# Attention's position tables, requested one head pair earlier and ahead of the weight pieces

**Profiler page.** How to read it: one execution, slowest core, us unless ns; L and a number is a source line. 1 busy time by engine, 2 the same in 40 slices (tenths; PEclk the granted TensorE clock), 3 DMA queues, 4 the chain that set the end, 5 groups by cost and what they waited for, 6 DMA issues and landing times.

```text
span 2929.7 us, 44923 instructions; the slowest of 8 cores (2902.6 to 2929.7 us)
## 1 busy us (share of the span) xinstructions
PE 2557.6 (87%) x15696; PEld 1130.2 (39%) x15696; DVE 1185.6 (40%) x1808; ACT 1068.7 (36%) x1887; POOL 208.6 (7%) x275
## 2 busy tenths in 40 slices
PE   1778778999998977999998788899999898789997
PEld 0323223444443532444443232234444354334443
DVE  0445444532324655423334444453232355642333
ACT  2435445520314345302233544563022424541123
POOL 1001010000000021000000010000000001200000
PEclk9879787999999988999999888899999998999998
DMA  9542233254542311444446222114553231113232
GB/s 196 115 80 37 41 55 66 43 102 89 110 90 44 66 28 33 77 96 94 94 73 124 41 41 41 34 30 87 97 105 72 44 75 33 30 29 58 44 58 87
DMA packets 107594, 202.24 MB, mean 69 GB/s; under 512 B 41904, under 2 KB 52144, under 8 KB 107376
## 3 DMA queue, kind: packets, MB, share of 16 engines
q0 software_dynamic: 76592, 154.23, 31.4%
q1 hardware_dynamic: 30784, 45.14, 4.7%
HBM read 315.02 MB, written 31.46 MB: 118 GB/s over the span
## 4 chain that ended last, share of the span: by engine, by line
PE 76%; DMA 7%; ACT 6%; issue 5%; DVE 5%; DVEq 0%; SPq 0%; ACTq 0%; POOL 0%; POOLq 0%
PE ps L639 44%; PE ps L1270 6%; PE ps L868 6%; DMA scr<-rpbp 3%; PE ps L661 3%; PE ps L825 3%; PE ps L1236 2%; PE ps L918 2%; PE ps L1394 2%; PE ps L963 2%; ACT hTs L617 2%; PE ps L567 1%; PE ps L921 1%; DMA xTs<-xT 1%; PE ps L977 1%
## 5 line engine op out<-in xcount | busy, mean ns | idle before, releaser
L639 PE MATMUL ps<-hTs,ring 128*128 128x512 bf16 x3072 | 687.5, 386 | 42.8 <-ACT hTs L617 41.8
L639 PE MATMUL ps<-big,ring 128*128 128x512 bf16 x3072 | 680.1, 379 | 0.4
L703 ACT ACTIVATE big<-ps 128x512 f32<-128x512 f32 x384 | 229.2, 597 | 801.1 <-PE ps L639 796.1
L639 PEld LDWEIGHTS ps<-hTs,ring 128*128 128x128 bf16 x3072 | 302.3, 99 | 416.1 <-issue 70.7
L705 DVE TENSOR_TENSOR big<-big 128x512 bf16<-128x512 f32 x384 | 266.0, 693 | 448.2 <-ACT big L703 448.2
L639 PEld LDWEIGHTS ps<-big,ring 128*128 128x128 bf16 x3072 | 299.4, 98 | 359.2
L677 DVE SCALAR_TENSOR_TENSOR xTs<-ps,mod,xTs 128x512 f32<-128x512 f32 x240 | 180.1, 751 | 551.1 <-PE ps L639 509.8
L560 ACT ACTIVATE scr<-xTs 128x512 bf16<-128x512 f32 x216 | 133.4, 626 | 409.4 <-DVE xTs L677 306.8
L936 ACT ACTIVATE scr<-scr 128x512 bf16<-128x512 f32 (+7 forms) x384 | 174.3, 500 | 258.8 <-DVE scr L988 125.5
L401 POOL DMA_DIRECT2D ring<-wall x140 | 100.1, 715 | 1896.9 <-PE ps L639 1003.8
L868 PE MATMUL ps<-hTs,ring 128*128 128x512 bf16 x768 | 226.2, 450 | 6.3 <-DVE scr L804 3.4
(11 more groups left out here) (90 smaller groups left out, 1916.5 us busy)
## 6 DMA issues: line engine op xcount, KB each, us to landing
ring<-wall POOLq DMA_DIRECT2D x140, 1024.0 KB, 9.8
vo<-big SPq DMA_DIRECT2D x48, 256.0 KB, 4.5
kTo<-big SPq DMA_DIRECT2D x48, 256.0 KB, 2.0
scr<-big SPq DMA_DIRECT2D x128, 54.0 KB, 3.1
xTs<-xT SPq DMA_DIRECT2D x3, 2048.0 KB, 25.3
yT<-scr SPq DMA_DIRECT2D x24, 256.0 KB, 2.2
scr<-rpbp POOLq DMA_DIRECT2D x32, 136.0 KB, 11.4
big<-ckT POOLq DMA_DIRECT2D x2, 512.0 KB, 7.3
```

The costliest lines, as they stand in the source:

```text
L639: ins = e.matmul(ps[pi][:, :], lhsT=w[:, kc, fc * fw:(fc + 1) * fw], rhs=src[:, kc, t * 512:(t + 1) * 512], start=(kc == 0), stop=(kc == n ...
L703: P.op("act", lambda e: e.activation(out=ta[:, :], in_=ps[pi][:, :], func=AF.Relu), reads=[ps_r[pi]], writes=[ta_r])
```

**Old kernel.**

- time, median of 3 runs: 2930.84 us
- profiled execution, slowest core's span: 2931.26 us, 2929.7 us
- spans of the cores: 2902.6 to 2929.7 us
- busy share: TensorE, VectorE, ScalarE, GpSimd: 87%, 40%, 36%, 7%
- mean granted TensorE clock of the core: 0.930
- strips (`scr<-rpbp`) on the chain that ended last: 3%
- strip loads: 32, 136.0 KB each, median 11.4 us from issue to landing
- weight pieces: 140, 1024.0 KB written each, median 9.8 us

**Reference program.**

```python
def na_latent(h, k_ctx, v_ctx, w_qkv, w_o, rpb):
    # rpb (H, 2*WIN_ROWS_MAX-1, 2*WIN_COLS-1)
    q, k, v = jnp.split(h @ w_qkv, 3, axis=-1)
    ...
    rel = rpb[:, d_row[:, None, None, :, None], d_col[None, :, :, None, :]]
    bias = jnp.where(mask, rel, -jnp.inf)
    s_loc = jnp.einsum('brjqhd,brjkhd->bhrjqk', qg, kb) * scale + bias[None]
    s_ctx = jnp.einsum('brjqhd,blhd->bhrjql', qg, k_ctx) * scale
    p = jax.nn.softmax(jnp.concatenate([s_loc, s_ctx], axis=-1), axis=-1)
    o = (jnp.einsum('bhrjqk,brjkhd->brjqhd', p[..., :n_loc], vb)
         + jnp.einsum('bhrjql,blhd->brjqhd', p[..., n_loc:], v_ctx))
    return o.reshape(b, t, D_MODEL) @ w_o
```

**Patch.** The strips of pair 1 are requested before the loop over pairs. Those of pair `hp + 2` are requested at the end of pair `hp`, after its last `build_T` and before the call that asks for a weight piece. So far those of pair `hp + 1` were requested at the start of pair `hp`.

```diff
             for w in range(2):
                 qk_group(0, w, t, True)
 
+        hankel_load(2)
+        hankel_load(3)
         OA = [4, 5]
         SA = [6, 7]
...
             if hp < 7:
                 fills = [lambda t=t, w=w: qk_group(hp + 1, w, t, False)
                          for t in range(NT) for w in range(2)]
-                hankel_load(2 * hp + 2)
-                hankel_load(2 * hp + 3)
             tbs = [lambda h=2 * hp + 2 + m, hf=hf: build_T(h, hf)
                    for m in range(2) for hf in range(2)] if hp < 7 else []
...
             while tbs:
                 tbs.pop(0)()
+            if hp < 6:
+                hankel_load(2 * hp + 4)
+                hankel_load(2 * hp + 5)
             if hp % 2 == 0 and hp < 7:
                 done_piece()
```

**Estimate beforehand.** TensorE was taken to bound the attention layers, stopping for late tables. Three times (10.2 + 3.2) is 40 us, kept as 38 for a modulation piece: 2930.8 - 38 = 2893 us, range 2873 to 2912.

**Outcome.** The edit saved 0.97% of the run time.

The changed kernel took 0.9903 of the time of the kernel before, with a 95% interval of 0.988 to 0.9925: about 28 us less (22 to 35). Its times were 2897.1, 2897.3 and 2904.7 us; three more of its runs, in which the cores of one die had a lower clock, and one run of the kernel before, at 3099.0 us, are left out of the ratio as slow. The profiled execution's slowest core spans 2895.5 us, against 2929.7 us before; over the eight cores the mean span fell by 30.9 us, from 2919.0 to 2888.1 us.

A forecast was written before the change was run, and what follows sets the result against it.

The forecast's parts named there:

- a pair earlier: GpSimd's table loads in the attention layers: requested one pair, some 40 us, earlier and placed ahead of the weight pieces.
- waits are not time: TensorE's table waits, 57.8 us: worth less than their sum, since VectorE and ScalarE catch up while TensorE stands.
- The term of the prediction: Three stalled pairs in each attention layer: 10.2 us saved per pair in layer 0, 3.2 in layer 2; 40 us, kept as 38.
- The way to end slower: Weight pieces behind two tables reach TensorE late; waits of 5 us or so move there in six places: 30 us, 2961 us.

**Why the prediction was right, and where its reasoning was not.**

The forecast was 38 us less, by taking away the waits of TensorE for the raw strips from which the position tables are built; measured were 28 us (22 to 35). The time lies inside the stated range of 2873 to 2912 us; the 38 us themselves lie just above what the interval allows.

**The cause.** The two strip loads of a head pair stood behind one or two weight pieces in GpSimd's DMA queue, and TensorE reached the table's matmuls before the strips had landed. In front of the pieces they landed 7.1 us after their issue where it had been 17.1 us, and TensorE's wait for them fell from 57.8 to 5.6 us. Two runs bear the cause out. With the strips put behind the first piece of a pair's end the waits were 36 to 46 us and the time 0.9926 of that before, although the request stood at the end of the pair, as in the change. With the strips left behind the pieces but asked for a true pair earlier the waits were gone and the time was 0.9877 of that before, although the order was that of before. Lateness against use is what costs; order and lead are two ways to cure it. TensorE's clock is not where the gain came from: its busy time was 2557.6 us before and 2559.5 us after, and its mean granted clock 0.930 and 0.933.

By the Trainium skill, "DMA: Bandwidth & Descriptors", section "Two DMAs through the same engine are not ordered", descriptors within one queue of one DMA engine start in order. The landing times agree: 17.1 us behind two pieces, 7.1 us in front.

**A step that was wrong: "a pair earlier".** The prediction said that the change asks for a table one pair, some 40 us, earlier, as this document's title says too. It does not. The end of pair `hp`, where the strips of pair `hp + 2` are now requested, is next to the start of pair `hp + 1`, where they were requested before; only the pieces lie between. The trace shows it: the strips are issued 0.6 us after the last key cast of the pair, before it was 2.0 us, and TensorE wants the first one 6.5 us (before) and 8.0 us (after) behind that cast, not 40. The gain is a swap in one queue. That the swap was enough is luck as far as the prediction goes, which counted on 40 us of lead and did not work out whether a strip in front of the pieces lands in time. It only just does: here the first of the two landed 5.4 us after its issue (7.1 us is the median of both), 6.0 us behind the cast, 2 us before it was wanted; at a transition of layer 2 it landed some 7.0 us behind the cast, and TensorE waited 1.7 us for it. This is also why 5.6 us of waits are left (3.6 to 15.5 us by core).

**A step that held: waits are not time.** The prediction took not the 57.8 us of waits but the longer time of the stalled pairs, and so came to 40 us. The runs show where most of the rest goes. Without any late strip TensorE waits at the very same place for VectorE. TensorE's timeline at the table's matmuls (L799, L804) in layer 0: first the kernel before, then the changed one, then the one with a true pair of lead.

```profile
288.64 0.38 PE L921 MATMUL ps<-scr,onesc 128*64 128x512 bf16 x2
301.94 0.47 PE L799 MATMUL ps<-Jb,scr 64*128 64x64 bf16 x6 [12.92 <-DMA scr<-rpbp]
302.18 0.60 PE L944 MATMUL ps<-big 64*128 64x512 bf16 x1
...
302.88 3.59 PE L868 MATMUL ps<-hTs,ring 128*128 128x512 bf16 x8
```

```profile
281.22 0.40 PE L799 MATMUL ps<-Jb,scr 64*128 64x64 bf16 x8
284.72 0.61 PE L946 MATMUL ps<-big 64*128 64x512 bf16 x2 [3.10 <-DVE scr L990]
285.32 3.57 PE L868 MATMUL ps<-hTs,ring 128*128 128x512 bf16 x8
```

```profile
285.78 0.40 PE L804 MATMUL ps<-Jb,scr 64*128 64x64 bf16 x8
289.29 0.39 PE L951 MATMUL ps<-big 64*128 64x512 bf16 x2 [3.11 <-DVE scr L995]
```

In the kernel before, VectorE had the 12.9 us to finish its additions (in 13 us of the stall it ran four instructions, 2.0 us), and the scores (L944) followed at once. In the other two the table is ready, and 3.1 us of waiting for VectorE's additions come to light. Over the kernel with true lead the sum agrees: 57.8 us of strip waits go, TensorE's waits for VectorE's additions rise from 35.9 to 57.7 us, the difference is 36.0 us, and the time fell by (1 - 0.9877) x 2932.5 = 36.1 us (2932.5 us is the median of the kernel before beside that run). That it agrees to a tenth is chance: these waits are those of the slowest core, and the strip waits of the kernel before ran from 49.7 to 60.4 us by core.

It also explains why a stall is not paid in proportion. Against the pairs with true lead (41.2 us in layer 0, 40.0 us in layer 2, means of three), the pairs of layer 0 that waited 12.2 us took 8.8 us longer, those of layer 2 that waited 6.3 us took 3.4 us longer, and with the strips between the pieces those of layer 0, which waited 7.5 us, took 2.6 us longer. Some 3 to 5 us of each wait were free. Not all of that is VectorE: in the pair shown, 12.9 us of waiting went and the pair became 8.0 us shorter, of which VectorE's wait explains 3.1 us and slower matmuls ahead of it 1.4 us (the last section has them).

**The size.** The change's own pairs show it: those of layer 0 fell from 50.0 to 42.0 us on the mean, those of layer 2 from 43.4 to 39.9 us, 3 x (8.0 + 3.5) = 34.5 us. The profiled span of the slowest core fell by 34.2 us, the mean span of the eight cores by 30.9 us. The term of the prediction was 3 x (10.2 + 3.2) less 2; its 10.2 us came from the longest of the three stalled pairs of layer 0 (51.0 us, where the mean was 50.0) and set it against a pair of layer 2, which holds no modulation piece (40.8 us, where layer 0 with true lead took 41.2). So the forecast was 3.5 us above what the pairs gave. The three timed runs give 28 us, with 31 and 34 us inside the interval. Whether the change falls short of a true pair of lead by the 8 us between the two ratios is open: their profiled spans, 2895.5 and 2895.6 us, do not differ, and the intervals of the ratios overlap. With no strip requested in the loop at all the time was 0.987 of that before, some 38 us less (34 to 43), so that is all there was to gain.

**The way to end slower** was that the pieces, now behind the strips, would come late. They landed 1.4 us later at the transition shown (14.0 to 15.4 us; over all 140 pieces the median went from 9.8 to 10.7 us), and TensorE's waits for pieces stayed at 37.1 and 1.2 us (36.7 and 1.8 us before).

**What to carry to other kernels.**

A small load that is needed soon should not stand behind a large prefetch in one queue: look at the time from issue to landing beside the size, and at what was issued just before. Read a change's distance from the place in the program, not from its name: moving a request from the start of one round to the end of the round before gives only the lead of what lies between, here the weight pieces. And before counting a wait as gain, look at what the waiting engine would have waited for next; here, with every strip in time, 22 of 58 us came back as waits for VectorE.

**What the runs showed of the hardware.**

In one head pair of layer 0, the clock that TensorE was granted was as low after a wait of 3.1 us as after one of 13 us. Busy time by stretch around the stall (stretch, its length, busy us and instructions of each engine, granted clock as a share of full speed, DMA): before, with 13 us of idle time, then after, with 3.1 us.

```profile
288.90:301.90 13.00, 0.12 (x2) 0.00 (x0) 1.98 (x4) 3.16 (x6) 0.00 (x0) 0.66 1.12 145
301.90:306.50 4.60, 4.56 (x20) 1.64 (x22) 0.69 (x1) 1.09 (x2) 0.00 (x0) 0.50 0.01 1
```

```profile
281.60:284.70 3.10, 0.02 (x1) 0.01 (x1) 1.41 (x3) 1.52 (x4) 0.00 (x0) 0.66 1.03 202
284.70:289.20 4.50, 4.48 (x14) 1.32 (x14) 1.14 (x3) 2.17 (x4) 0.00 (x0) 0.50 1.02 192
```

Both are followed by some 4.5 us at 0.50, the lower of the two levels (1.2 GHz), in which eight matmuls took 3.59 and 3.57 us. Taking the long wait away thus gave no clock back in this pair. That the short wait alone does this is not shown, for the clock of the changed kernel had been low shortly before it too. These are the eight matmuls ahead of the wait, before and after:

```profile
284.83 1.89 PE L868 MATMUL ps<-hTs,ring 128*128 128x512 bf16 x8
```

```profile
275.46 3.29 PE L868 MATMUL ps<-hTs,ring 128*128 128x512 bf16 x8
```

From 276 to 279 us the changed kernel was at 0.50, while the kernel before was at 1.00 from 280 to 289 us, with the same work and a wait of 0.40 us in front of it in both. Why the clock fell there is open.
